# Attention heads of an eight-head stage: values' two parts as one weight block, and another order on the vector engine

### Which function is being tuned?

```python
SEQ, MLA_HEADS, MLA_NOPE, MLA_ROPE, MLA_V = 512, 8, 64, 32, 64

def _mla(c_q, c_kv, k_r, cos, sin, q_norm, kv_norm, w_uq, w_ukv):
    ...                                   # q_nope, q_rope, k_nope, k_rope, v of 8 heads
    def block(args):                      # 128 queries at a time
        qn_b, qr_b = args
        s = (jnp.einsum('bqhd,bkhd->bhqk', qn_b, k_nope)
             + jnp.einsum('bqhr,bkr->bhqk', qr_b, k_rope)).astype(F32) * scale
        p = jax.nn.softmax(s, axis=-1).astype(v.dtype)
        return jnp.einsum('bhqk,bkhd->bqhd', p, v)
    ...
```

### Which lines change?

The values of a head are stored with the high and low part side by side (64 + 64 columns). For each block of 128 keys PE makes two products where it made three: the 128 columns as weights against the high part of the turned probabilities (rows 0 to 63 get high x high, rows 64 to 127 low x high), and the 64 high columns against the low part, added to rows 0 to 63. ACT copies rows 64 to 127 to an own buffer, and DVE adds them to rows 0 to 63 on the way to the output; before, ACT copied the finished rows. The sums of odd heads go to a second bank, which is taken from the rotation of the score banks, so that has three banks in place of four. In DVE's program of a round the low part now stands ahead of the maximum and the reciprocal; before, it stood behind them.

```diff
-        O, Q = m.ps[6], m.ps[7]
+        O, Q, HB = m.ps[6], m.ps[7], (m.ps[6], m.ps[3])
...
-                if i >= 4:
-                    pe.wait_ge(probs, i - 3)
+                if i >= 3:
+                    pe.wait_ge(probs, i - 2)
                 for n, (hk, hq) in enumerate(TERMS):
-                    last = pe.matmul(m.ps[i % 4][:, :], a.QS[h % 2][:, hq, t * P:(t + 1) * P], a.KS[h % 2][:, hk, :], start=(n == 0), stop=(n == 2))
+                    last = pe.matmul(m.ps[i % 3][:, :], a.QS[h % 2][:, hq, t * P:(t + 1) * P], a.KS[h % 2][:, hk, :], start=(n == 0), stop=(n == 2))
...
-                    if half == 0 and h >= 1:
-                        pe.wait_ge(head_home, h)
-                n = 0
+                    if half == 0 and h >= 2:
+                        pe.wait_ge(head_home, h - 1)
+                bank, cols = HB[h % 2], slice(half * 256, (half + 1) * 256)
                 for k in ks:
-                    for hv, hp in TERMS:
-                        last = pe.matmul(O[0:64, half * 256:(half + 1) * 256], a.VS[:, hv, k, h * 64:(h + 1) * 64], a.PT[:, u % 3, hp, k, :],
-                                         start=(k == 0 and n == 0), stop=(k == NT - 1 and n == 3 * len(ks) - 1))
-                        n += 1
+                    pe.matmul(bank[:, cols], a.VS[:, k, h, :, :].rearrange("p a n -> p (a n)"), a.PT[:, u % 3, 0, k, :],
+                              start=(k == 0), stop=(k == NT - 1), skip_group_check=True)
+                    last = pe.matmul(bank[0:64, cols], a.VS[:, k, h, 0, :], a.PT[:, u % 3, 1, k, :], start=False, stop=(k == NT - 1), skip_group_check=True)
...
                     act.wait_ge(pv, 4 * (hp + 1))
-                    act.copy(m.XT[64 * (hp % 2):64 * (hp % 2) + 64, hp // 2, :], O[0:64, :]).then_inc(head_home, 1)
+                    if hp:
+                        act.wait_ge(head_home, hp)
+                    act.copy(a.OT[0:64, :], HB[hp % 2][64:128, :]).then_inc(side_home, 1)
...
-            for step in range(NI + 4):
+            for step in range(NI + 8):
                 h, t = divmod(step, NT)
-                if step < NI:
-                    dve.wait_ge(scores, step + 1)
-                    ...
-                    dve.reduce_max(a.NM[:, step % 4:step % 4 + 1], m.ps[step % 4][:, :], AX.X, negate=True).then_inc(neg_max, 1)
-                if 1 <= step <= NI:
-                    i = step - 1
-                    ...
-                    dve.reciprocal(a.RC[:, i % 4:i % 4 + 1], a.SM[:, i % 4:i % 4 + 1]).then_inc(inv_sum, 1)
-                if step >= 4:
+                if 4 <= step < NI + 4:
                     i = step - 4
                     u = i // 2
                     dve.wait_ge(pt_high, i + 1)
...
                     dve.tensor_tensor(a.PT[:, u % 3, 1, :, i % 2 * P:(i % 2 + 1) * P], m.ps[4 + i % 2][:, :].rearrange("p (k n) -> p k n", k=NT),
                                       a.PT[:, u % 3, 0, :, i % 2 * P:(i % 2 + 1) * P].bitcast(F32), ALU.subtract).then_inc(pt_low, 1)
                 if step < NI:
+                    dve.wait_ge(scores, step + 1)
+                    ...
+                    dve.reduce_max(a.NM[:, step % 4:step % 4 + 1], m.ps[step % 3][:, :], AX.X, negate=True).then_inc(neg_max, 1)
+                if 1 <= step <= NI:
+                    i = step - 1
+                    ...
+                    dve.reciprocal(a.RC[:, i % 4:i % 4 + 1], a.SM[:, i % 4:i % 4 + 1]).then_inc(inv_sum, 1)
+                if step >= 11 and t == 3:
+                    hp = (step - 11) // NT
+                    dve.wait_ge(side_home, hp + 1)
+                    dve.tensor_tensor(m.XT[64 * (hp % 2):64 * (hp % 2) + 64, hp // 2, :], HB[hp % 2][0:64, :], a.OT[0:64, :], ALU.add).then_inc(head_home, 1)
+                if step < NI:
...
-                        a.VS = sbr(nc, c3, "VS", P, 2, NT, S)
+                        a.VS = sbr(nc, c3, "VS", P, NT, HEADS, 2, 64)
+                        a.OT = sb(nc, c3, "OT", P, S)
```

More of the change, by code:

```diff
@@ L480, in mla @@
              "k_done", "k_high", "k_low", "v_done", "v_high", "v_low", "scores", "neg_max", "probs", "inv_sum", "probs_normed",
-             "probs_t", "pt_high", "pt_low", "pv", "head_home", "rows_out", "kq_high", "kq_low")
+             "probs_t", "pt_high", "pt_low", "pv", "side_home", "head_home", "rows_out", "kq_high", "kq_low")
     with stage(nc, "mla", *names) as (block, sems):
@@ L484, in mla @@
          k_done, k_high, k_low, v_done, v_high, v_low, scores, neg_max, probs, inv_sum, probs_normed,
-         probs_t, pt_high, pt_low, pv, head_home, rows_out, kq_high, kq_low) = sems
+         probs_t, pt_high, pt_low, pv, side_home, head_home, rows_out, kq_high, kq_low) = sems
         w = m.w_mla
@@ L608, in _ @@
                         act.wait_ge(probs_t, step - 3)
-                    act.activation(PR[:, step % 4, :], m.ps[step % 4][:, :], ACT.Exp, bias=a.NM[:, step % 4:step % 4 + 1],
+                    act.activation(PR[:, step % 4, :], m.ps[step % 3][:, :], ACT.Exp, bias=a.NM[:, step % 4:step % 4 + 1],
                                    accum_out=a.SM[:, step % 4:step % 4 + 1]).then_inc(probs, 1)
@@ L612, in _ @@
                         act.wait_ge(v_done, t + 1)
-                        act.copy(a.VS[:, 0, t, :], O[:, :]).then_inc(v_high, 1)
+                        act.copy(a.VS[:, t, :, 0, :], O[:, :].rearrange("p (h n) -> p h n", h=HEADS)).then_inc(v_high, 1)
                     if t == 3 and 1 <= h <= 4:
@@ L616, in _ @@
                         act.copy(mx.KQ[:, kq, 0, c, :], (mx.MK, mx.MQ)[kq][:, c, :]).then_inc(kq_high, 1)
-            act.wait_ge(head_home, HEADS)
+            act.wait_ge(side_home, HEADS)
         @block.vector
@@ L632, in key_low @@
                 dve.tensor_tensor(a.KS[h % 2][0:64, 1, :], Q[0:64, :], a.KS[h % 2][0:64, 0, :].bitcast(F32), ALU.subtract).then_inc(k_low, 1)
-            for step in range(NI + 4):
+            for step in range(NI + 8):
                 h, t = divmod(step, NT)
-                if step < NI:
-                    dve.wait_ge(scores, step + 1)
-                    if step >= 4:
-                        dve.wait_ge(probs, step - 3)
-                    dve.reduce_max(a.NM[:, step % 4:step % 4 + 1], m.ps[step % 4][:, :], AX.X, negate=True).then_inc(neg_max, 1)
-                if 1 <= step <= NI:
-                    i = step - 1
-                    dve.wait_ge(probs, i + 1)
-                    if i >= 4:
-                        dve.wait_ge(probs_normed, i - 3)
-                    dve.reciprocal(a.RC[:, i % 4:i % 4 + 1], a.SM[:, i % 4:i % 4 + 1]).then_inc(inv_sum, 1)
-                if step >= 4:
+                if 4 <= step < NI + 4:
                     i = step - 4
@@ L655, in _ @@
                 if step < NI:
+                    dve.wait_ge(scores, step + 1)
+                    if step >= 4:
+                        dve.wait_ge(probs, step - 3)
+                    dve.reduce_max(a.NM[:, step % 4:step % 4 + 1], m.ps[step % 3][:, :], AX.X, negate=True).then_inc(neg_max, 1)
+                if 1 <= step <= NI:
+                    i = step - 1
+                    dve.wait_ge(probs, i + 1)
+                    if i >= 4:
+                        dve.wait_ge(probs_normed, i - 3)
+                    dve.reciprocal(a.RC[:, i % 4:i % 4 + 1], a.SM[:, i % 4:i % 4 + 1]).then_inc(inv_sum, 1)
[4 more added lines that the diff above has]
+                if step < NI:
                     if h + 1 < HEADS:
@@ L662, in _ @@
                         dve.wait_ge(v_high, t + 1)
-                        dve.tensor_tensor(a.VS[:, 1, t, :], O[:, :], a.VS[:, 0, t, :].bitcast(F32), ALU.subtract).then_inc(v_low, 1)
+                        dve.tensor_tensor(a.VS[:, t, :, 1, :], O[:, :].rearrange("p (h n) -> p h n", h=HEADS), a.VS[:, t, :, 0, :].bitcast(F32), ALU.subtract).then_inc(v_low, 1)
                     if t == 1 and 2 <= h <= 5:
@@ L668, in _ @@
             dve.wait_ge(kq_low, 4)
+            dve.wait_ge(head_home, HEADS)
         @block.gpsimd
```

### Where does the old version spend its time?

How to read it: one execution, slowest core, us unless ns; L and a number is a source line. 1 busy time by engine, 2 the same in 40 slices (tenths; PEclk the granted TensorE clock), 3 DMA queues, 4 the chain that set the end, 5 groups by cost and what they waited for, 6 DMA issues and landing times. The chain is left out here.

```text
span 1985.8 us, 22140 instructions
## 1 busy us (share of the span) xinstructions
PE 1701.5 (86%) x8018; PEld 1327.2 (67%) x8018; DVE 1151.4 (58%) x1718; ACT 897.6 (45%) x1356; POOL 633.9 (32%) x337
## 2 busy tenths in 40 slices
PE   5999897859982999987949991799896789999997
PEld 4876644748862876752838881687686578888885
DVE  4936565559965745656858985396464423224142
ACT  3246576238865235656337882435361331111111
POOL 2336632112211334731202210253622224444341
PEclk9999998969995999998969996899898899999998
DMA  4201011069954211020167972320000232222311
GB/s 188 83 32 45 33 53 64 15 273 356 375 206 198 93 45 45 1 75 27 69 256 296 367 300 115 132 106 22 20 1 1 85 127 102 90 106 85 106 64 53
DMA packets 40480, 233.93 MB, mean 118 GB/s; under 512 B 9316, under 2 KB 9700, under 8 KB 20660
## 3 DMA queue, kind: packets, MB, share of 16 engines
q1 hardware_dynamic: 31012, 215.46, 28.5%
q0 software_dynamic: 9216, 16.80, 2.3%
q10 hardware_dynamic: 144, 0.26, 0.1%
HBM read 226.03 MB, written 23.23 MB: 126 GB/s over the span
## 5 line engine op out<-in xcount | busy, mean ns | idle before, releaser
L259 PE MATMUL bank<-XS,WS 128*128 128x512 f32 x864 | 206.2, 401 | 15.5 <-DVE WS L384 15.5
L2549 POOL TENSOR_TENSOR WS<-ring,WS 128x2048 fp32r<-128x2048 f32 x31 | 149.3, 4816 | 188.3 <-ACT WS L2537 188.3
L259 PEld LDWEIGHTS bank<-XS,WS 128*128 128x128 f32 x864 | 165.1, 191 | 56.4 <-DVE WS L384 16.2
L1382 PE MATMUL bank<-WS,XS 128*128 128x512 f32 x768 | 189.1, 403 | 1.1 <-DVE XS L1502 1.1
L2537 ACT CAST WS<-ring 128x2048 fp32r<-128x2048 f32 x31 | 59.3, 1913 | 271.4 <-PE bank L2566 143.8
L2566 PE MATMUL bank<-XS,WS 128*128 128x512 f32 x768 | 174.9, 389 | 2.7 <-DVEq L2595 2.7
L2584 PE MATMUL bank<-WS,US 128*128 128x512 f32 x768 | 174.7, 389 | 0.0
L1382 PEld LDWEIGHTS bank<-WS,XS 128*128 128x128 f32 x768 | 146.1, 194 | 32.2 <-DVE XS L1502 1.9
L2566 PEld LDWEIGHTS bank<-XS,WS 128*128 128x128 f32 x768 | 144.1, 188 | 32.8 <-POOLq L2545 2.9
L2584 PEld LDWEIGHTS bank<-WS,US 128*128 128x128 f32 x768 | 144.1, 188 | 29.9
L1846 PE MATMUL bank<-XS,WS 128*128 128x512 f32 x576 | 135.7, 396 | 4.9 <-POOLq L2035 3.9
(11 more groups left out here) (532 smaller groups left out, 3476.1 us busy)
## 6 DMA issues: line engine op xcount, KB each, us to landing
raw<-in_w_exp SPq DMA_DIRECT2D x16, 2048.0 KB, 14.2
DN<-in_w_exp SPq DMA_DIRECT2D x32, 1024.0 KB
ring<-in_w_ff SPq DMA_DIRECT2D x32, 1024.0 KB, 4.8
raw<-in_w_in SPq DMA_DIRECT2D x20, 1024.0 KB, 5.0
GU<-in_w_exp SPq DMA_DIRECT2D x8, 2048.0 KB, 16.8
XT<-in_w_exp SPq DMA_DIRECT2D x8, 2048.0 KB, 16.7
ring<-in_w_in SPq DMA_DIRECT2D x12, 1024.0 KB, 5.0
raw<-in_w_out SPq DMA_DIRECT2D x8, 1024.0 KB, 4.9
```

The lines of the kernel that those rows point to most:

```text
L259: last = pe.matmul(m.ps[g % 8][:, :], WS[:, i % 2, hw, at:at + P], XS[:, hx, k, :], start=(step == 0), stop=(step == 3 * KD - 1))
L1382: last = pe.matmul(m.ps[2 + e % 2][:, :], r.XS[:, e % 2, hx, 4 * half + k, :], r.WS[:, half, hw, k * S:(k + 1) * S], start=(half == 0 and ...
L2549: pool.tensor_tensor(f.WS[:, q % 2, 1, :], f.ring[:, q % 4, :], f.WS[:, q % 2, 0, :].bitcast(F32), ALU.subtract).then_inc(w_low, 1)
```

### How fast was the old version?

| | before |
|---|---|
| time, median of 3 runs | 1989.71 us (1984.46 to 1992.0) |
| profiled execution: its own time, its span | 1987.81 us, 1985.8 us |
| busy over the whole span: PE, DVE, ACT, POOL | 86%, 58%, 45%, 32% |
| the stage in the first layer, 184 to 204 us, busy of 20.00 us: PE, DVE, ACT, POOL | 20.00, 14.52, 13.90, 14.49 us |
| the same 20 us: granted TensorE clock | 1.00 |
| stage's waits, 160 to 236 us: POOL for DVE's reciprocal | 17.9 us, 26 times |
| ACT's exponential for DVE's maximum | 13.9 us, 19 times |
| DVE's maximum for PE's scores | 11.5 us, 15 times |

### What was expected?

The prediction took a closed chain through ACT and DVE, 2.71 us a round against 2.43, as the bound: 28 x 0.28 = 8 us a layer, 16 in both, so 1990 + 16 = 2006 us, range 1992 to 2024.

### Faster or slower?

Slower: a run takes 0.93% more time than it did.

The changed kernel takes 2007.09 us (median of 5 runs, 2004.4 to 2011.27) where the kernel before took 1989.71 us: a ratio of 1.0093, 95% interval 1.0083 to 1.0104, slower by some 17 us. The profiled span went from 1985.8 to 2005.0 us.

A forecast was written before the change was run, and what follows sets the result against it.

The forecast's parts named there:

- The ring: DVE's new order makes high part, low part, maximum and exponential follow strictly: 2.71 us a round against 2.43 before.
- the sum of 16: Whole forecast loss over both layers: 8 us a layer, 16 us in both, added to 1990 us.
- the term of the rounds: From step 4 on, 28 rounds in a layer each cost 0.28 us more: 8 us a layer.
- PE's part: Four products for six free some 0.26 us of PE in each of 64 rounds, not expected to reach the end.
- The other side: Rival: the four steps have overlooked slack, PE still sets the pace, 16 us saved, 1973 us; faster by over 0.5%: 0.11.

### Why was the prediction right?

The forecast was 2006 us, and 2007.09 was measured; the cause that it named is the one that the runs show. The main cause of the 17 us is DVE's new order: with the low part ahead of the maximum, ACT's high part, DVE's low part, DVE's maximum and ACT's exponential follow each other strictly, and a round takes the sum of the four. Put into the old kernel alone, that order took the time from 1990.0 to 2005.4 us; taken out of the changed kernel alone, it brought 1981.4 us.

- **The ring.** That the four steps close a ring was forecast and is what the trace shows; its price was forecast at 2.71 us a round and measured at 2.61. One link was too long: from low part to maximum the forecast took the low part's own duration, 0.69 us, but the next instruction on DVE starts 0.61 us after it (193.10 and 193.71), within its recorded 0.69 us. Against that, four rounds of each layer take some 3.12 us (197.04 to 200.16 between exponentials), as a further rounding copy of ACT stands behind the exponential and so within the ring; the forecast said that ACT's other copies fit into its waits, which holds only for those between high part and exponential. From the fifth round to the last, the mean was (239.83 - 167.31) / 27 = 2.69 us, against (231.73 - 165.97) / 27 = 2.44 before: 0.25 us more a round, where 0.28 had been put. The forecast set the ring against the mean of uneven rounds and did not work out why the long ones, 3.55 and 3.04 us before, should keep to it, beyond saying that PE had time to spare. They did (2.61 us each), while the short rounds of the same head, 1.84 and 1.83 us, grew to 2.61 and 3.12.
- **What was left out.** The tail behind the last round: DVE's addition of 0.68 us behind ACT's copy, and PE at a granted clock of 0.59 for four microseconds. It grew by 1.2 us in the first layer and 2.0 in the second, from 8.8 us. With the low part put back behind the maximum and the addition kept, the tail took 9.2 us in both layers at a clock of 1.00, so the addition, with fewer products ahead of it, accounts for some 0.4 us of the growth in each; the rest came together with the lower clock, and what the clock cost by itself was not tried. With 14.8 us of the rounds the tail's 3.2 make 18.0 of the span's 19.2. That the sum of 16 came so near is in part luck: the term of the rounds was a little large, and this one was missing.
- **PE's part.** The forecast said that four products for six would free 0.26 us of PE a round and that it would not reach the end. They freed 0.22 us (0.55 against 0.77), and it did not: with the order alone put into the old kernel and its three products kept, it took 2005.4 us against the 2007.1 of the whole change, with overlapping intervals of their ratios to the kernel before (1.0069 to 1.0102 and 1.0083 to 1.0104).
- **The other side.** That PE would go on setting the pace, and 16 us would be saved, did not hold in the changed kernel. With the low part put back behind the maximum and all else of the change kept, about half of it was had: 8.6 us. Even there PE meets DVE, which had got the addition: in the short rounds the transposes start right behind the low part's end (191.91 behind 191.76, 193.76 behind 193.62), and those two rounds got no shorter (1.85 and 2.09 us, 1.84 and 1.83 before).

In the kernel before, from 160 to 230 us, PE's matmuls with their modelled ends filled 68.98 of 70 us, its weight loads 50.78, and POOL was busy for 52.91, DVE for 50.01, ACT for 48.33. The change without its new order, which takes two products in six from PE, made the kernel 8.6 us faster. In the changed kernel no engine's share named the bound (PE 63.88 with its modelled ends, 41.66 in weight loads; DVE 49.11, POOL 50.13, ACT 44.51): what bound it was a chain through two engines with waits on both (from 160 to 236 us ACT 27.2 us for the maximum, DVE 21.7 us for the high part). The Trainium skill, "Perfetto Trace Analysis", section "Identifying the Most-Contended Engine", says to optimize the most contended engine first, and to judge TensorE by its useful arithmetic and its weight loads rather than by the time of its matmuls. By weight loads POOL stood ahead of PE in the kernel before, and still work taken from PE paid; in the changed kernel neither count points to the chain.

### What carries over to other kernels?

Where two engines hand work to each other twice in a round, write down both programs in order and follow the waits around: if moving one instruction ahead makes every step wait for the one before it, the round costs the sum of the links, whatever the engines' busy shares say. Price the links by distances between starts, not by durations. And measure the parts of a mixed change apart: here one part brought 8.6 us and the other cost 15.4, and together they cost 17.4, not 6.8, since work saved on PE is worth nothing once PE is not what ends the round, and a longer tail came on top.

### What did the runs show of the hardware?

Two things had not been expected. When POOL's multiplication and a DVE subtraction whose two inputs both lie in SBUF (the low parts of the next stage's queries and keys) overlapped, one of them got longer, and which one depended on the order. The first fence is the timeline of the kernel before, the second that of the changed one:

```profile
198.44 1.56 POOL L686 TENSOR_SCALAR XT<-XT,RC 128x512 f32<-128x512 f32 x1 [1.99 <-DVE RC L646]
...
198.85 0.82 DVE L667 TENSOR_TENSOR KQ<-MK,KQ 128x512 fp32r<-128x512 f32 x1
```

```profile
191.77 0.67 DVE L672 TENSOR_TENSOR KQ<-MQ,KQ 128x512 fp32r<-128x512 f32 x1
...
191.95 1.93 POOL L692 TENSOR_SCALAR XT<-XT,RC 128x512 f32<-128x512 f32 x1 [1.04 <-DVE RC L655]
```

In the kernel before (first fence), POOL had started at 198.44 and kept its 1.56 us, and DVE, from 198.85, took 0.82. In the changed kernel (second fence) DVE started first and took 0.67, and POOL took 1.93 in place of 1.56. In the kernel with the low part split into two instructions of 256 columns, DVE started only 0.14 us behind POOL (188.97 and 188.83) and took 1.09 us. The low part, with one input in PSUM, kept its 0.66 to 0.69 us beside POOL in every kernel in which it has 512 columns. The Trainium skill, "SBUF — State Buffer", section "SBUF: two separate sides", says that the two share a pair of ports as an exclusive lock, also for a DVE operation with two SBUF inputs, and that whichever comes second is blocked entirely. The trace agrees on who loses, not on how much: DVE's subtraction ended at 199.67, ahead of POOL's recorded end at 200.00, though POOL's recorded spans are rough.

The other is TensorE's clock. It was granted at 1.00 through all rounds of the ring, with PE waiting in many of them, and fell behind the last rounds: 0.59 between 242 and 246 us, between the levels of 2.4 and 1.2 GHz, and 0.50, the lower level, from 861 to 864 us in the second layer. Just before, PE had sat idle for 1.50 us ahead of the transposes at 239.34 and for 1.51 us ahead of those at 241.95. The latter four took 1.09 us (the former 0.63). In the kernel before the clock stayed at 1.00 up to 242 us and fell only in the next stage (0.50 from 246 to 250 us), where the clock of the changed kernel fell once more (0.50 from 255 to 260).
